# First norm and modulation of a two-layer diffusion backbone: slab products between the chunks' products, row sums of squares by ScalarE, vector loads on the other queue

**Profiler page.** How to read it: one execution, slowest core, us unless ns; L and a number is a source line. 1 busy time by engine, 2 the same in 40 slices (tenths; PEclk the granted TensorE clock), 3 DMA queues, 4 the chain that set the end, 5 groups by cost and what they waited for, 6 DMA issues and landing times.

```text
span 1457.0 us, 24014 instructions
## 1 busy us (share of the span) xinstructions
PE 1422.4 (98%) x8927; PEld 1370.1 (94%) x8927; DVE 909.2 (62%) x1658; ACT 589.7 (40%) x1075; POOL 177.3 (12%) x173
## 2 busy tenths in 40 slices
PE   5999999999999999999999999999999999999998
PEld 4899999999988999999989999999999989999998
DVE  4776565646875877777877666655435574554333
ACT  3544545443334533332344454545333353333322
POOL 2221020111222000000112111101222300000000
PEclk7999999999999999999999999999999999999999
DMA  9532122346775554546834322232344633333341
GB/s 339 201 122 90 58 84 91 116 152 239 247 235 198 206 210 175 194 152 223 270 134 135 115 87 72 103 102 87 108 143 140 239 111 129 130 115 109 102 137 44
DMA packets 68492, 216.49 MB, mean 149 GB/s; under 512 B 7912, under 2 KB 9256, under 8 KB 68136
## 3 DMA queue, kind: packets, MB, share of 16 engines
q1 hardware_dynamic: 55736, 168.50, 33.7%
q10 hardware_dynamic: 12240, 45.62, 9.0%
q0 software_dynamic: 416, 1.05, 0.3%
HBM read 213.03 MB, written 2.11 MB: 148 GB/s over the span
## 4 chain that ended last, share of the span: by engine, by line
PE 94%; DVE 2%; issue 2%; ACT 1%; DMA 0%; POOL 0%; ACTq 0%; POOLq 0%; DVEq 0%
PE bank L774 29%; PE bank L776 28%; PE bank L775 28%; PE tr L942 2%; PE sc L918 2%; PE tr L927 2%; PE tr L874 1%; PE sc L845 1%; DVE w_lo L1350 1%; DMA tok<-in_x_prompt 0%; DVE nx L1607 0%; PE bank L951 0%; ACT h_hi L1262 0%; DVE h_lo L1355 0%; DVE nf L1612 0%
## 5 line engine op out<-in xcount | busy, mean ns | idle before, releaser
L774 PE MATMUL bank<-h_hi,w_lo 128*128 128x384 f32 x1664 | 566.9, 341 | 8.3 <-DVE h_lo L1355 8.2
L776 PE MATMUL bank<-h_hi,w_hi 128*128 128x384 f32 x1664 | 557.5, 335 | 0.0
L775 PE MATMUL bank<-h_lo,w_hi 128*128 128x384 f32 x1664 | 557.1, 335 | 0.0
L1350 DVE TENSOR_TENSOR w_lo<-raw,w_hi 128x1024 fp32r<-128x1024 f32 (+3 forms) x352 | 388.1, 1103 | 249.8 <-ACT w_hi L1088 249.5
L1088 ACT CAST w_hi<-raw 128x1024 fp32r<-128x1024 f32 (+3 forms) x352 | 323.3, 921 | 131.3 <-PE bank L776 112.5
L774 PEld LDWEIGHTS bank<-h_hi,w_lo 128*128 128x128 f32 x1664 | 313.2, 188 | 18.8 <-issue 15.6
L775 PEld LDWEIGHTS bank<-h_lo,w_hi 128*128 128x128 f32 x1664 | 313.5, 188 | 0.0
L776 PEld LDWEIGHTS bank<-h_hi,w_hi 128*128 128x128 f32 x1664 | 313.0, 188 | 0.0
L774 PE MATMUL bank<-br_hi,w_lo 128*128 128x384 f32 x384 | 131.0, 341 | 4.1 <-DVE w_lo L1350 4.1
L776 PE MATMUL bank<-br_hi,w_hi 128*128 128x384 f32 x384 | 128.5, 335 | 0.0
L775 PE MATMUL bank<-br_lo,w_hi 128*128 128x384 f32 x384 | 128.4, 334 | 0.0
(11 more groups left out here) (194 smaller groups left out, 1310.4 us busy)
## 6 DMA issues: line engine op xcount, KB each, us to landing
raw<-in_w_pack SPq DMA_DIRECT2D x224, 512.0 KB, 4.4
mod_t<-in_w_mod_t ACTq DMA_DIRECT2D x48, 512.0 KB, 3.5
raw<-in_w_pack SPq DMA_DIRECT2D x64, 256.0 KB, 2.9
raw<-in_w_pack SPq DMA_DIRECT2D x32, 384.0 KB, 3.9
raw<-in_w_pack SPq DMA_DIRECT2D x32, 320.0 KB, 3.6
start_w<-in_w_mod_pack SPq DMA_DIRECT2D x12, 512.0 KB, 12.1
tail_w<-in_w_mod_pack ACTq DMA_DIRECT2D x12, 512.0 KB, 6.6
mod_w<-in_w_mod_pack ACTq DMA_DIRECT2D x8, 512.0 KB, 6.8
```

What stands on the lines that cost most here:

```text
L774: pe.matmul(out, w[1], r[0], start=start, stop=False)
L775: pe.matmul(out, w[0], r[1], start=False, stop=False)
L776: return pe.matmul(out, w[0], r[0], start=False, stop=stop)
L1350: dve.tensor_tensor(to, src, hi.bitcast(F32), ALU.subtract).then_inc(lo_ready.sem, 1)
```

**Old kernel.**

| | before |
|---|---|
| time, median of 3 runs | 1462.54 us (1462.19 to 1462.69) |
| profiled execution, span | 1457.0 us |
| TensorE busy | 1422.4 us, 98% |
| VectorE busy | 909.2 us, 62% |
| ScalarE busy | 589.7 us, 40% |
| GpSimd busy | 177.3 us, 12% |
| mean granted TensorE clock | 0.994 |
| TensorE's share of the chain that ended last | 94% |

**Computes.**

```
mod = silu(cond) @ w_mod + b_mod               # cond (1024), w_mod (1024, 6*1024)
sh1, sc1, g1, sh2, sc2, g2 = split(mod, 6)     # c for 256 latent, c_ctx for 128 context tokens
h = x * rsqrt(mean(x*x, -1) + EPS) * g_mix * (1 + sc1) + sh1
... = h @ w_in                                 # then attention, conv, pooling, gates, FFN
```

**Modification.** Vector loads move from the queue that SyncE issues (where they stood ahead of the first slab loads) to ScalarE's, behind the token loads. The conditioning is transposed ahead of the tokens, the vectors of both layers in the middle of them. ScalarE squares and sums whole token rows (`row_sq`, `row_ms`), in place of its squares per chunk, GpSimd's adds and TensorE's statistics. On TensorE, slab products stand one at a time between the products of single chunks: slabs 0 and 1, broadcast, turns, slab 2, chunk 0, slab 3, chunk 1, turns 2 and 3, slab 4, chunk 2, slab 5, chunk 3, and so on. ScalarE copies slab row k+2 out behind chunk k of h.

```diff
         tail_h0 = place("tail_h0", [P, SLAB], at=place.end - DC * T * 4)
         h_lo = place("h_lo", [P, DC, T], F32R)
         tail_h1 = place("tail_h1", [P, SLAB], at=place.end - DC * T * 4)
+        row_sq = place("row_sq", [P, TT, D], at=top - DC * T * 4)
...
-        x_ms, x_rs = st[:, 0:3], st[:, 4:7]
+        x_ms, x_rs, row_ms = st[:, 0:3], st[:, 4:7], st[:, 72:75]
...
             sp.dma_start(const[:, 0:NK_FIRST], io["const"][:, 0:NK_FIRST]).then_inc(loaded.sem, 16)
             sp.dma_start(c_raw[0:DC, :], io["c"].rearrange("a (k p) -> (a k) p", p=P)).then_inc(loaded.sem, 16)
             sp.dma_start(c_raw[DC:2 * DC, :], io["c_ctx"].rearrange("(k p) -> k p", p=P)).then_inc(loaded.sem, 16)
-            for k in range(10):
-                load_vector(sp, k)
             for k in range(8):
                 if k == 2:
                     slab(0, 0)
...
             pe.wait_ge(*loaded(0, 2))
+            pe.transpose(tr[:, 1, 0:2 * DC], c_raw[:, :], const[0:2 * DC, K_ID:K_ID + 2 * DC]).then_inc(turned.sem, 1)
             pe.wait_ge(*tok_in(0, TT - 1))
             for k in range(DC):
                 if k >= RING:
@@ -965,35 +965,53 @@
                 for t in range(TT):
                     ins = pe.transpose(bank[:, k % RING, P * t:P * t + P], tok[:, t, P * k:P * k + P], ident)
                 ins.then_inc(turned.sem, 1)
-            pe.transpose(tr[:, 1, 0:2 * DC], c_raw[:, :], const[0:2 * DC, K_ID:K_ID + 2 * DC]).then_inc(turned.sem, 1)
-            pe.wait_ge(*vectors_in(0, 9))
+                if k == 3:
+
+                    pe.wait_ge(*vectors_in(0, 9))
+                    for l in range(DEPTH):
+                        ins = pe.transpose(tr[:, 0, P * l:P * l + NV], vec_raw[:, l, :], const[0:NV, K_ID:K_ID + NV])
+                    ins.then_inc(turned.sem, 1)
+            pe.wait_ge(*evicted(0, 0))
             for l in range(DEPTH):
-                if l:
-                    pe.wait_ge(*evicted(0, 2 * l - 1))
-                pe.transpose(tr[:, 0, P * l:P * l + NV], vec_raw[:, l, :], const[0:NV, K_ID:K_ID + NV])\
-                    .then_inc(turned.sem, 1)
-                pe.wait_ge(*evicted(0, 2 * l))
-                pe.matmul(tr[:, 0, 256 + 4 * l:256 + 4 * l + 4], const[:, K_PERM:K_PERM + P],
-                          vec_all[:, l, V_GAIN:V_GAIN + 4], start=True, stop=True).then_inc(turned.sem, 1)
-            pe.wait_ge(*evicted(0, 2 * DEPTH - 1))
+                ins = pe.matmul(tr[:, 0, 256 + 4 * l:256 + 4 * l + 4], const[:, K_PERM:K_PERM + P],
+                                vec_all[:, l, V_GAIN:V_GAIN + 4], start=True, stop=True)
+            ins.then_inc(turned.sem, 1)
+
+            def start_mod(k):
+
+                pe.wait_ge(*start_in[k % 6](0, k // 6))
+                if k >= 4:
+                    pe.wait_ge(*start_ready(0, k - 4))
+                mod_matmul(start_bank[k % 4], start_slot(k), start_sum.sem)
+
+            def start_turn(k):
+
+                pe.wait_ge(*start_row_ready(0, k))
+                mod_turn(start_bank[k % 4], next_row[:, k % 2, :], start_col.sem)
+
+            def start_chunk(k):
+                three_units(0, N_Q, lambda d: h_ready(0, d), range(k, k + 1))
+
             pe.wait_ge(*cond_ready(0, 1))
 
+            pe.wait_ge(*x_ready(0, -1))
+            start_mod(0)
+            start_mod(1)
+            pe.wait_ge(*evicted(0, 1))
+            broadcast(0, 0)
+            start_turn(0)
+            start_turn(1)
+            start_mod(2)
             for j in range(4):
-                for k in (2 * j, 2 * j + 1):
-                    pe.wait_ge(*start_in[k % 6](0, k // 6))
-                    if k >= 4:
-                        pe.wait_ge(*start_ready(0, k - 4))
-                    mod_matmul(start_bank[k % 4], start_slot(k), start_sum.sem)
-                for k in (2 * j, 2 * j + 1):
-                    pe.wait_ge(*start_row_ready(0, k))
-                    mod_turn(start_bank[k % 4], next_row[:, k % 2, :], start_col.sem)
-                if j == 0:
-                    statistics(0, 0)
-                    broadcast(0, 0)
-                    three_units(0, N_Q, lambda k: h_ready(0, k), range(2))
-                if j > 1:
-                    three_units(0, N_Q, lambda k: h_ready(0, k), range(2 * j - 2, 2 * j))
-            three_units(0, N_Q, lambda k: h_ready(0, k), range(6, 8))
+                start_chunk(2 * j)
+                if j < 3:
+                    start_mod(2 * j + 3)
+                start_chunk(2 * j + 1)
+                if j < 3:
+                    start_turn(2 * j + 2)
+                    start_turn(2 * j + 3)
+                if j < 2:
+                    start_mod(2 * j + 4)
 
             for l in range(DEPTH):
...
@@ -1252,8 +1270,6 @@
                 shift = (M_SH1, M_SH2)[which]
                 for d in range(DC):
                     if which == 0 and d % 2 == 0:
-                        if d and start:
-                            start(d // 2)
                         act.wait_ge(*gain_ready(l, d // 2))
                     elif d == 0:
                         act.wait_ge(*gain_ready(l, 4))
@@ -1262,6 +1278,8 @@
                         ins = act.activation(h_hi[:, d, part], nx[:, d % 4, part], ACT.Identity,
                                              scale=gain[:, which, d, c:c + 1], bias=modc[:, shift + d, c:c + 1])
                     ins.then_inc(h_hi_ready.sem, 1)
+                    if start and d + 2 < DC:
+                        start(d + 2)
                     if which == 0 and d == 4:
                         split(l, LOOKAHEAD)
...
             for t in range(TT):
                 rows = io["x_sample"][0, P * t:P * t + P, :] if t < 2 else io["x_prompt"][0]
                 act.dma_start(tok[:, t, :], rows).then_inc(tok_in.sem, 16)
-            for k in range(DC):
-                if k == 4:
-                    act.wait_ge(*turned(0, DC))
-                    act.activation(cond_t[:, 0, :], tr[:, 1, 0:2 * DC], ACT.Tanh, scale=0.5).then_inc(cond_tanh.sem, 1)
-                    act.copy(cond_t[:, 1, :], tr[:, 1, 0:2 * DC]).then_inc(cond_tanh.sem, 1)
-                    act.activation(cond_sg[:, 0, :], c_raw[:, :], ACT.Tanh, scale=0.5).then_inc(cond_tanh.sem, 1)
-                act.wait_ge(*x_ready(0, k - 8))
+            for k in range(10):
+                load_vector(act, k)
+            act.wait_ge(*turned(0, 0))
+            act.activation(cond_t[:, 0, :], tr[:, 1, 0:2 * DC], ACT.Tanh, scale=0.5).then_inc(cond_tanh.sem, 1)
+            act.copy(cond_t[:, 1, :], tr[:, 1, 0:2 * DC]).then_inc(cond_tanh.sem, 1)
+            act.activation(cond_sg[:, 0, :], c_raw[:, :], ACT.Tanh, scale=0.5).then_inc(cond_tanh.sem, 1)
+            act.wait_ge(*tok_in(0, TT - 1))
+            for t in range(TT):
+                ins = act.activation(row_sq[:, t, :], tok[:, t, :], ACT.Square, scale=D ** -0.5, accum_out=row_ms[:, t:t + 1])
+            ins.then_inc(x_stat.sem, 1)
+
+            def start_row(k):
+
+                act.wait_ge(*start_sum(0, k))
                 if k >= 2:
-                    act.wait_ge(*x_summed(0, k - 2 - 7))
-                act.activation(x_sq[:, k % 2, :], x[:, k, :], ACT.Square).then_inc(x_squared.sem, 1)
-
-            def start(j):
-
-                for k in (2 * j, 2 * j + 1):
-                    act.wait_ge(*start_sum(0, k))
-                    if k >= 2:
-                        act.wait_ge(*start_col(0, k - 2))
-                    act.copy(next_row[:, k % 2, :], start_bank[k % 4][:, 0:2 * P]).then_inc(start_row_ready.sem, 1)
-
-            start(0)
+                    act.wait_ge(*start_col(0, k - 2))
+                act.copy(next_row[:, k % 2, :], start_bank[k % 4][:, 0:2 * P]).then_inc(start_row_ready.sem, 1)
+
+            start_row(0)
+            start_row(1)
             for n in range(LOOKAHEAD):
                 split(0, n)
-            norm(0, 0, start)
+            norm(0, 0, start_row)
...
-            def mean_square(l, which):
+            def mean_square(l, which, at):
 
                 dve.wait_ge(*x_stat(l, which))
-                dve.tensor_scalar(x_ms, tr[:, 0, 0:TT], EPS, None, ALU.add).then_inc(x_ms_ready.sem, 1)
+                dve.tensor_scalar(x_ms, at, EPS, None, ALU.add).then_inc(x_ms_ready.sem, 1)
...
             dve.nop().then_inc(dot_both.sem, 1)
             dve.nop().then_inc(dot_ready.sem, 1)
             dve.nop().then_inc(tail_ready.sem, 3)
-            for k in range(DC):
-                dve.wait_ge(*turned(0, k))
-                dve.tensor_copy(x[:, k, :], bank[:, k % RING, 0:T]).then_inc(x_ready.sem, 1)
             s = chain.made(dve.memset(cond[:, :, :], 0.0))
             dve.wait_ge(*cond_tanh(0, 1))
             s = chain.made(dve.scalar_tensor_tensor(cond_t[:, 0, :], cond_t[:, 0, :], 1.0, cond_t[:, 1, :], ALU.add, ALU.mult))
@@ -1673,12 +1688,18 @@
             dve.wait_ge(*cond_tanh(0, 2))
             dve.scalar_tensor_tensor(cond_sg[:, 1, :], cond_sg[:, 0, :], 1.0, c_raw[:, :], ALU.add, ALU.mult)\
```

(35 more changed lines are left out.)

**Predicted.** The first stage was taken as the bound, its gains or losses reaching the end whole: first chunk 3 us earlier, chunks 3 us longer, half the clock risk included, giving 1463.0 us, range 1459.5 to 1467.5.

**After the run.** The edit hardly moved the run time (+0.38%).

| | before | after |
|---|---|---|
| time, median | 1462.37 us (4 runs, 1458.56 to 1462.69) | 1466.48 us (4 runs, 1466.28 to 1467.83) |
| ratio to before | | 1.0038, 95% interval 1.0025 to 1.0050 |
| again, other rounds | 1461.48 us (11 runs, 1459.83 to 1463.28) | 1467.29 us (5 runs, 1466.36 to 1467.81) |
| ratio there | | 1.0042, 95% interval 1.0028 to 1.0056 |

The kernel became slower, by 4.1 us in the first rounds and 5.8 in the second. The execution of before that was profiled took 1458.56 us and was its fastest, so the two spans (1457.0 and 1464.6 us) stand further apart than the medians.

What follows compares the result with a forecast made beforehand.

Steps and rivals of the forecast that it cites:

- the balance: In the first stage, a first chunk some 3 us earlier was to be given back by chunks taking about 28.3 us, before 25.3.
- Bound, and where time counts: Up to the first full weight unit; TensorE is back to back behind it, so each microsecond there reaches the end whole.
- First chunk near 27 us, 3 us earlier: Start of the first stage: copies end at 15.6 us, columns about 21, splits 24.5, norm and low part another 2.5.
- Three waits of some 9 us in place of 3: Among the eight chunks: three 3.7 us turn-to-low-part gaps, two filled by about 1 us, expose some 9 us; before, about 3.
- 1 less for a slab product: Among the eight chunks: before had one slab product more inside the stretch; a slab product was put at about 1 us.
- The clock in the waits, taken at half its risk: In the gaps between chunks, the granted clock might fall and chunks run at 1.2 GHz; half that risk was included.
- strongest way to slower: A low-clock pause recurs in the chunk gaps, chunks run at 1.2 GHz, time about 1468 us; slower overall had chance 0.32.
- Row sums off the path: At the start, row sums, GpSimd's adds and the statistics products were claimed to lie off the path to the first chunk.

**Why the prediction was wrong.**

The forecast was no change, 1463.0 us; the kernel took 1466.48 us, 4.1 above before (95% interval of the ratio 1.0025 to 1.0050). The step that failed is the balance: the forecast let the first chunk start 3 us earlier and the eight chunks take 3 us longer. In the traces the first chunk started 0.6 us earlier and the chunks took 6.6 us longer. In what follows, the mark is the first product behind the fourth weight unit, which ends the first stage.

**The main cause is the new order on TensorE.** The turns that give chunks 2j+2 and 2j+3 their columns stand directly ahead of chunk 2j+2, with at most one slab product between, so TensorE waits 2.06, 2.05 and 3.05 us for VectorE ahead of chunks 2, 4 and 6, and the clock falls to 1.2 GHz behind two of these waits. With only this order put into the kernel before, it took 1467.6 us, 6.1 above before. With only this order taken out of the kernel after, it took 1458.7 us, 2.0 below before in its own rounds. With slab products and turns one pair earlier, which leaves only a 1.23 us wait, at chunk 6, it took 1453.6 us.

**Bound, and where time counts: right.** The forecast said that the stage reaches the end whole. In 14 traced executions the time from the mark to the end of the span was 1397.3 us where no stretch at 1.2 GHz lay behind the mark (the last 2 us or so aside), and 1.5 to 2.8 us more where one did. From after to early turns the mark moved from 65.66 to 54.34 us, 11.3 earlier, and the profiled execution got 13.0 us shorter; the rest is such a stretch, which after's execution had at 435.7 to 438.9 us. From before to after the stage grew by 6.0 us and the medians by less, 4.1 and 5.8; the traced execution of before was its fastest.

**First chunk near 27 us, 3 us earlier: wrong.** It started at 29.43, where before had 30.05; in four more traces with this start it came at 30.3 to 31.0 us. So the new start gained 0.6 us at most, and the term was mis-sized by 2.4 to 4.0 us. The forecast let the slab loads delay the tokens, which fits (token transposes from 10.17 us, where before has 8.63 and the kernel with the vector loads back ahead of the slab loads 8.19). It left out that the vector loads, moved behind the tokens, are waited for between chunks 3 and 4 of the transposes. TensorE stood there for 3.28 us, until the last of ten small loads. With the vector loads issued by GpSimd the stall was gone, the first chunk started at 25.52 us and the kernel took 1463.2 us, 1.6 above before in its own rounds. The Trainium skill (DMA: Bandwidth & Descriptors, section on queues, rings and completion order) says that each DMA engine takes descriptors of one ring in order and goes round between queues; the last load's 5.5 us from issue to landing on GpSimd's queue, against 8.8 from its issue to the product that waited for it on the tokens' queue, agrees. Why it came 6.1 us later than the tokens ahead of it is not shown.

**Three waits of some 9 us in place of 3: right in kind, wrong in the sum.** TensorE was idle for 7.2 us among the eight chunks and in before for 2.3, so 4.9 us were added, not 6. The sum made of the forecast's own terms was not right either: 25.3 us, 6 more of waiting and 1 less for a slab product make 30.3 and not the 28.3 that stood there. With the idle time as measured and 0.9 us for the slab product the same sum gives 25.3 + 4.9 - 0.9 = 29.3.

**The clock in the waits, taken at half its risk: too small.** The chunks took 31.9 us (58.27 + 3.1 - 29.43), 2.6 above that corrected sum. The mean granted clock over the chunks was 0.84, and 0.90 in before; as an estimate, 0.16 of 31.97 us less 0.10 of 25.35 us is 2.6 us lost to it. It was 0.50 at 39.7 to 43.0 and at 50.0 to 53.2 us, with TensorE busy throughout. In all six profiled executions that kept these waits empty, it rose during the first chunks and then fell twice more, so this was the likely case and not the exception. Filling the waits with short unread products, with the chunks as long behind their turns as before, kept the clock up from 36.1 to 60 us and shortened the stretch from the first chunk to the mark from 37.3 to 34.0 us, by 3.3; the time fell by 1.8, as that execution had a stretch at 1.2 GHz far behind the stage that cost 1.6. Even so the kernel stayed 4.0 us above before, so the clock alone did not make it slower. The forecast's strongest way to slower was this mechanism, with 1468 us. The Trainium skill (TensorE: Matmul & The Clock Gate, Part 1 on the clock gate) says that the slow state is the default and that activity lifts it; the granted clock of 1.0 with the waits filled agrees.

So 29.43 + 31.9 is 61.4 us for the end of the chunks where the forecast had 55.3: 2.4 us from the start, 1.0 from the sum of the waits, 2.6 from the clock.

**Row sums off the path: not contradicted.** Without the new order, all the rest of the change, row sums and loads together, gave 1458.7 against 1460.7 us. What the row sums alone give was not measured.

**What to carry to other kernels.**

When work is interleaved on one engine, count from the product that makes an operand to the product that needs it, through all engines between, and put at least that much other work between them. Here 3.7 us of copy, gain, norm and split lie between a turn and the low part that its chunk needs. One slab product between left waits of 2 us, two chunks alone left one of 1.23 us, and two chunks with two slab products, about 5.5 us, left none. Moving the same products one pair earlier turned a loss of 4 to 6 us into a gain of 7 to 8; part of the gain is that slab products filled time ahead of the first chunk and that the clock was full when the chunks began.

A wait of 2 us on TensorE can cost twice, once as itself and once as the half-rate stretch that came behind it here. Small loads that an engine waits for should not stand behind large ones on the same queue. A wait that names only the loads that its product reads (the last of the ten is not read there) was not tried.

Two executions of one kernel can differ by a stretch of low clock far from the change. Comparing the stage by its own marks, and the rest separately, kept the two apart here.

**What was not expected of the hardware.**

An 8 KB load issued at 7.46 us behind 1.5 MB of tokens and nine small loads held TensorE until 16.27 us, though the tokens were there at 10.17; issued by GpSimd at 6.78 us, beside the same tokens and slabs, it landed in 5.5 us.

Removing idle time did not always help. With the vectors' transposes behind all tokens the stall in the middle went away, but one of 2.25 us came behind the tokens and the clock was at 1.2 GHz from 16.9 to 23.6 us. The first chunk came at 30.57 us and the time stayed (1467.0 against 1467.3 us).

The kernel before itself spreads from 1458.6 to 1463.7 us, mostly with mean granted clocks of 0.992 to 0.994, while the kernel with early turns stayed within 1453.3 to 1455.0. Falls of the clock at moments that differ from run to run are one source of such a spread: the changed kernel had a stretch at 1.2 GHz at 435.7 to 438.9 us in one of its two traced executions and not in the other, and it cost 1.6 us; the kernel with early turns differs in the same way, at 424 us. Of before only one execution was traced, so its own spread stays open.
